# A hybrid decoder layer: the mixers' output product, six of eight contraction tiles as three passes of high and low parts

## The edit

Contraction tiles 2 and 3 stay in f32. For tiles 0, 1, 4, 5, 6 and 7 `w_out` is split once into a high part (twelve ACT copies of 128x512, `w_out_upper`) and a low part in place of the f32 tile (twelve DVE subtractions, `w_out_lower`). The rows of `mix(c)` are split per chunk: the attention's by `attended_upper` and `attended_lower` (128x256), the DeltaNet's by the copy that was there before (it now writes fp32r) and `gated_lower` (128x512, from PSUM). `mix(c)` takes the tiles in the order 2, 3, 0, 1, 4, 5, 6, 7, and waits for the gated rows only at tile 4. Since the high parts of tiles 4 and 5 lie in `DD`, the first half of the gate weights is loaded elsewhere, and of the first expert's tiles 4 and 5 are now the ones loaded later, where 6 and 7 were.

```diff
-        PG = [... for o in (6 * TW, 6 * TW)]
+        PG = [... for o in (4 * TW, 6 * TW)]
...
-        MXB = XA[:, 0:4, :]
+        MIX_SPLITS = 4 + 2 * 6
+        mix_b = [[w_hi[0][:, (2 * c + j) * SEQ:(2 * c + j + 1) * SEQ].rearrange("p (h n) -> p h n", n=P)
+                  for j in range(2)] for c in range(2)]
+        mix_a_hi = [v.rearrange("p (h n) -> p h n", n=P)[:, 0:2, :] for v in (VTR[:, 3, :], S2R[:, 2, :])]
+        MIX_ORDER = (4, 5, 0, 1, 6, 7)
+        DDR = WR[:, 12288:16384].rearrange("p (h c s n) -> p h c s n", h=HB, c=NT, s=2)
+        def w_out_hi(k, half):
+            if k in (4, 5):
+                return DDR[:, 2 * (k - 4) + half, :, 0, :]
+            at = (0, 1, 6, 7).index(k) * FE + half * 512
+            return WR[:, at:at + 512].rearrange("p (c n) -> p c n", n=P)
+        def w_out_part(ring, k, half):
+            at = (2 * KD + k) * FE + half * 512
+            return ring[:, at:at + 512].rearrange("p (c n) -> p c n", n=P)
...
# SyncE: first expert's tiles
-            for k in range(6):
+            for k in (0, 1, 2, 3, 6, 7):
...
-            for k in (6, 7):
+            for k in (4, 5):
...
# TensorE
             def y_transpose(c):
                 pe.wait_ge(y_gated, c + 1)
                 if c:
                     pe.wait_ge(mix_ready, c)
+                    pe.wait_ge(x_lo, 4 + 2 * c)
...
             def mix(c):
...
-                pe.wait_ge(mix_ready, c + 1)
-                for half in range(2):
-                    for k in range(KD):
-                        y = MXA[:, k, s] if k < 4 else MXB[:, k - 4, s]
-                        last = mm(bank[5 + half], y, dn_tile[k][:, half * 512:(half + 1) * 512],
-                                  start=(k == 0), stop=(k == KD - 1))
+                for k in (2, 3, 0, 1, 4, 5, 6, 7):
+                    if k in (2, 3):
+                        for half in range(2):
+                            mm(bank[5 + half], MXA[:, k, s], dn_tile[k][:, half * 512:(half + 1) * 512],
+                               start=(k == 2), stop=False)
+                        continue
+                    if c == 0:
+                        pe.wait_ge(wi_hi, MIX_SPLITS + 2 * MIX_ORDER.index(k) + 2)
+                        pe.wait_ge(wi_lo, MIX_SPLITS + 2 * MIX_ORDER.index(k) + 2)
+                    if k == 0:
+                        pe.wait_ge(x_hi, 4 + c + 1)
+                        pe.wait_ge(x_lo, 4 + 2 * c + 1)
+                    if k == 4:
+                        pe.wait_ge(mix_ready, c + 1)
+                        pe.wait_ge(x_lo, 4 + 2 * c + 2)
+                    if k < 4:
+                        high, low = mix_a_hi[c % 2][:, k, :], MXAR[:, k, s]
+                    else:
+                        high, low = mix_b[c % 2][0][:, k - 4, :], mix_b[c % 2][1][:, k - 4, :]
+                    for y, w in ((high, w_out_hi), (low, w_out_hi), (high, None)):
+                        for half in range(2):
+                            out = bank[5 + half].rearrange("p (c n) -> p c n", n=P)
+                            last = mm(out, y, w(k, half) if w else w_out_part(WR, k, half),
+                                      start=False, stop=(k == KD - 1 and w is None))
...
# ScalarE
+            def w_out_upper(ks):
+                act.wait_ge(ld_wout, 16)
+                for k in ks:
+                    for half in range(2):
+                        A(w_out_hi(k, half), w_out_part(W, k, half), ACT.Copy).then_inc(wi_hi, 1)
+            def attended_upper(c):
+                if c >= 2:
+                    act.wait_ge(mix_mm, c - 1)
+                A(mix_a_hi[c % 2], MXA[:, 0:2, c * P:(c + 1) * P], ACT.Copy).then_inc(x_hi, 1)
...
+            act.wait_ge(inv_a, (LEVELS - 1) * HB)
+            w_out_upper(MIX_ORDER[0:2])
             act.wait_ge(evac_done, 16)
             silu(ZT[:, :, :], 4)
...
+            act.wait_ge(o_evac, HA // 2)
+            attended_upper(0)
+            attended_upper(1)
             scan_evac(0)
             rms(0)
             scan_evac(1)
+            w_out_upper(MIX_ORDER[2:6])
             y_evac_t(0)
...
             x1_evac(0)
+            attended_upper(2)
             y_evac_t(2)
             deviation(1)
             x1_evac(1)
+            attended_upper(3)
             y_evac_t(3)
...
# VectorE
             update_last(3)
+            def w_out_lower(ks):
+                for k in ks:
+                    for half in range(2):
+                        dve.wait_ge(wi_hi, MIX_SPLITS + 2 * MIX_ORDER.index(k) + half + 1)
+                        V.tensor_tensor(w_out_part(WR, k, half), w_out_part(W, k, half),
+                                        w_out_hi(k, half).bitcast(F32), ALU.subtract).then_inc(wi_lo, 1)
+            def attended_lower(c):
+                dve.wait_ge(x_hi, 4 + c + 1)
+                s = slice(c * P, (c + 1) * P)
+                V.tensor_tensor(MXAR[:, 0:2, s], MXA[:, 0:2, s], mix_a_hi[c % 2].bitcast(F32),
+                                ALU.subtract).then_inc(x_lo, 1)
+            def gated_lower(c):
+                dve.wait_ge(mix_ready, c + 1)
+                high, low = mix_b[c % 2]
+                V.tensor_tensor(low, bank[4].rearrange("p (h n) -> p h n", n=P), high.bitcast(F32),
+                                ALU.subtract).then_inc(x_lo, 1)
+            w_out_lower(MIX_ORDER[0:2])
...
             state(0)
+            attended_lower(0)
             y_scale(0)
             state(1)
+            w_out_lower(MIX_ORDER[2:6])
             y_scale(1)
+            gated_lower(0)
             state(2)
+            attended_lower(1)
             residual(0)
+            gated_lower(1)
             y_scale(2)
             residual(1)
+            attended_lower(2)
+            gated_lower(2)
             y_scale(3)
             residual(2)
+            attended_lower(3)
+            gated_lower(3)
             residual(3)
```

More of the change, by code:

```diff
@@ L149, in hybrid_layer @@
         DD = W[:, 12288:16384].rearrange("p (h c s n) -> p h c s n", h=HB, c=NT, s=2)
-        PG = [W[:, o:o + BLK].rearrange("p (k n) -> p k n", k=KD) for o in (6 * TW, 6 * TW)]
+        PG = [W[:, o:o + BLK].rearrange("p (k n) -> p k n", k=KD) for o in (4 * TW, 6 * TW)]
         X1C = W[:, 4 * TW:6 * TW].rearrange("p (k n) -> p k n", k=KD)
@@ L161, in hybrid_layer @@
         ZT = sb("ZT", [P, NT, SEQ])
+        with nc.sbuf_tensor("S2R", [P, 3, SEQ], F32R) as S2R:
+            pass
         S2 = sb("S2", [P, 3, SEQ])
@@ L170, in hybrid_layer @@
             XTL = front.enter_context(nc.sbuf_tensor("XTL", [P, KD, SEQ], F32R))
+            with nc.sbuf_tensor("MXAR", [P, 4, SEQ], F32R) as MXAR:
+                pass
             MXA = sf("MXA", [P, 4, SEQ])
@@ L173, in hybrid_layer @@
             DT = sf("DT", [P, 12, SEQ])
+            with nc.sbuf_tensor("VTR", [P, NT, SEQ], F32R) as VTR:
+                pass
             VT = sf("VT", [P, NT, SEQ])
@@ L798, in mix @@
                 s = slice(c * P, (c + 1) * P)
+                if c:
+                    pe.wait_ge(mix_read, c)
                 if c == 0:
                     pe.wait_ge(ld_wout, 16)
-                else:
-                    pe.wait_ge(mix_read, c)
-                pe.wait_ge(mix_ready, c + 1)
-                for half in range(2):
-                    for k in range(KD):
-                        y = MXA[:, k, s] if k < 4 else MXB[:, k - 4, s]
-                        last = mm(bank[5 + half], y, dn_tile[k][:, half * 512:(half + 1) * 512],
-                                  start=(k == 0), stop=(k == KD - 1))
+                for k in (2, 3, 0, 1, 4, 5, 6, 7):
[22 more added lines that the diff above has]
+                                      start=False, stop=(k == KD - 1 and w is None))
                 last.then_inc(mix_mm, 1)
@@ L1262, in y_evac_t @@
                 act.wait_ge(yt_mm, c + 1)
-                A(MXB[:, :, c * P:(c + 1) * P], bank[4].rearrange("p (h n) -> p h n", n=P),
-                  ACT.Copy).then_inc(mix_ready, 1)
+                A(mix_b[c % 2][0], bank[4].rearrange("p (h n) -> p h n", n=P), ACT.Copy).then_inc(mix_ready, 1)
             def deviation(t, norm=0):
```

## The program it belongs to

```python
hproj = jnp.dot(x, w_in[i])
ya = dilated_attention(qa, ka, va)                    # 512 x 512
yb = gated_deltanet(jnp.concatenate([qb, kb, vb]), zb, bb, ab, ...)   # 512 x 512
mix = jnp.dot(jnp.concatenate([ya, yb], axis=-1), w_out[i])
x = layer_norm(DEEPNORM_ALPHA * x + mix, ln1_g[i], ln1_b[i])
ffn = moe(x, ...)                                     # top 4 of 32 experts
ple = jax.nn.sigmoid(jnp.dot(x, w_ple_gate[i]) + b) * jnp.dot(p[i], w_ple_proj[i])
x = layer_norm(DEEPNORM_ALPHA * x + ffn + ple, ln2_g[i], ln2_b[i])
```

## Baseline

| what | value |
|---|---|
| time, median of 3 runs | 1628.91 us |
| profiled execution, its own time | 1632.25 us |
| its span in the profile | 1630.4 us |
| TensorE matmuls (PE) busy | 1514.5 us (93%) |
| VectorE (DVE) busy | 1307.2 us (80%) |
| ScalarE (ACT) busy | 1055.8 us (65%) |
| GpSimd (POOL) busy | 596.7 us (37%) |
| chain that ended last, by engine | PE 57%, DVE 17%, DMA 13%, issue 8%, ACT 5% |
| chain, share of L807 (the output product) | 3% |
| mean granted TensorE clock | 0.96 |

### One profiled run, no edit

One profiled execution on the slowest core, in us unless ns is written; L12 is line 12 of the kernel. 1 busy time (PEld: TensorE's weight loads), 2 busy tenths in 40 slices (PEclk: granted clock), 3 DMA queues, 4 the chain that ended last, 5 costly groups with the idle time before them and its releaser, 6 DMA issues.

```text
span 1630.4 us, 20539 instructions
## 1 busy us (share of the span) xinstructions
PE 1514.5 (93%) x6772; PEld 1118.4 (69%) x6772; DVE 1307.2 (80%) x1060; ACT 1055.8 (65%) x879; POOL 596.7 (37%) x161
## 2 busy tenths in 40 slices
PE   7989987989898899999989999999899999999987
PEld 6766666964354677777768777677677776777763
DVE  6186655624286899999999998999999999899954
ACT  4154454231114698798887887888778887798743
POOL 0000211000001027866740674467442685157603
PEclk9999998999888899999999999999999999999999
DMA  8230005002239799999999999999999999999943
GB/s 285 83 104 0 1 1 207 0 1 69 90 141 391 291 400 410 402 402 401 405 387 384 407 392 384 393 406 389 373 408 391 401 397 375 396 393 389 409 153 129
DMA packets 98331, 466.41 MB, mean 286 GB/s; under 512 B 13122, under 2 KB 13634, under 8 KB 65092
## 3 DMA queue, kind: packets, MB, share of 16 engines
q1 hardware_dynamic: 91124, 449.10, 69.4%
q0 software_dynamic: 7168, 16.79, 4.2%
HBM read 452.87 MB, written 21.63 MB: 291 GB/s over the span
## 4 chain that ended last, share of the span: by engine, by line
PE 57%; DVE 17%; DMA 13%; issue 8%; ACT 5%; DVEq 0%; SPq 0%; ACTq 0%
DMA W<-in_w_down_dram 13%; PE PS L924 11%; DVE WR L1912 11%; PE PS L976 5%; PE PS L929 5%; PE PS L1000 4%; PE PS L832 3%; PE PS L524 3%; PE PS L807 3%; PE PS L522 3%; PE PS L984 2%; PE PS L569 1%; PE PS L685 1%; ACT QKR L1347 1%; PE PS L696 1%
## 5 line engine op out<-in xcount | busy, mean ns | idle before, releaser
L1912 DVE TENSOR_TENSOR WR<-W,w_hi 128x2048 fp32r<-128x2048 f32 x383 | 854.4, 2280 | 31.9 <-ACT w_hi L1381 31.4
L1381 ACT ACTIVATE w_hi<-W 128x2048 fp32r<-128x2048 f32 x383 | 721.9, 1915 | 128.8 <-PE PS L924 52.6
L2101 POOL COPY g_idx<-slots 128x1 int32 (+1 forms) x16 | 108.5, 6784 | 144.5 <-DMA total_rows<-QK,d_few 79.1
L944 PE MATMUL PS<-WR,xh 128*128 128x512 f32 x512 | 147.4, 410 | 9.0 <-DVE WR L1912 4.1
L2116 POOL DMA_INDIRECT total_rows<-ET,d_idx x16 | 121.1, 7566 | 88.6 <-ACT ET L1364 87.2
L2101 POOL COPY g_few<-slots 64x1 int32 (+1 forms) x16 | 51.3, 3208 | 268.3 <-DMA total_rows<-ET,d_idx 100.0
L939 PE MATMUL PS<-w_hi,xh 128*128 128x512 f32 x512 | 143.1, 402 | 2.5 <-ACT w_hi L1381 2.5
L924 PE MATMUL PS<-w_hi,xh 128*128 128x512 f32 x512 | 139.8, 395 | 0.0
L924 PE MATMUL PS<-w_hi,xl 128*128 128x512 f32 x512 | 137.8, 391 | 0.0
L929 PE MATMUL PS<-WR,xh 128*128 128x512 f32 x512 | 137.4, 390 | 0.0
L944 PEld LDWEIGHTS PS<-WR,xh 128*128 128x128 f32 x512 | 90.7, 189 | 56.8 <-DVE WR L1912 41.0
(11 more groups left out here) (372 smaller groups left out, 2445.8 us busy)
## 6 DMA issues: line engine op xcount, KB each, us to landing
W<-in_w_gate_up_dram SPq DMA_DIRECT2D x256, 1024.0 KB, 19.7
W<-in_w_down_dram SPq DMA_DIRECT2D x128, 1024.0 KB, 20.9
W<-in_w_in_dram SPq DMA_DIRECT2D x6, 2048.0 KB, 9.4
W<-in_w_out_dram SPq DMA_DIRECT2D x1, 4096.0 KB, 13.9
W<-in_w_ple_gate_dram SPq DMA_DIRECT2D x2, 2048.0 KB
XA<-in_xT_dram SPq DMA_DIRECT2D x4, 512.0 KB, 6.9
W<-in_w_in_dram SPq DMA_DIRECT2D x4, 512.0 KB, 7.5
QK<-in_x_dram SPq DMA_DIRECT2D x1, 2048.0 KB, 7.7
```

Of the source, the lines that this page charges most:

```text
L944: last = mm(bank[n], xh[:, k, :], gu_lo[k][:, n * 512:(n + 1) * 512], start=False, stop=(k == KD - 1))
L1381: A(w_hi[k % HI_SLOTS][:, :], raws[k], ACT.Copy).then_inc(hi_ready, 1)
L1912: V.tensor_tensor(lows[k], raws[k], w_hi[k % HI_SLOTS][:, :].bitcast(F32), ALU.subtract).then_inc(lo_ready, 1)
L2101: G.tensor_copy(idx, tokens).then_inc(gi_ready, 1)
```

## On the chip

The kernel needs nearly the same time, 0.33% less.

| | before | changed kernel |
|---|---|---|
| time, median (14 runs each) | 1630.59 us (1621.33 to 1635.55) | 1624.01 us (1620.62 to 1628.95) |
| ratio to before, 95% interval | | 0.9967 [0.9953, 0.9982] |
| profiled execution: time, span | 1632.25 us, 1630.4 us | 1624.52 us, 1622.7 us |

A forecast was written before the change was run, and what follows sets the result against it. The prediction took TensorE to set the end, with the four output products almost bare in the chain of waits. It summed 8.4 + 1.2 - 2.4 = 7.2 us saved, giving 1621.7 us, between 1617 and 1627.

The forecast's parts named there:

- 48 products, 0.175 us saved in each, 8.4 us: Output products: three fp32r passes (0.68 us) replace one f32 product (0.858 us) in twelve of sixteen, four calls; 8.4 us saved.
- Another 1.2 us from the new order of the contraction tiles: Third and fourth output calls: tiles 2, 3, 0, 1 precede the wait for transposed gated rows, saving 1.2 us.
- a way to fail in such a wait: Last three output products: TensorE waits some 3 us in each for the gated rows' low part, behind VectorE's whole residual.
- The recurrence starts 2.4 us later, for four copies stand ahead of the SiLU: ScalarE: four copies wait for the inverse's last first-step product, ahead of table load and SiLU; recurrence about 2.4 us later.
- its worst case: Low-part waits in the output products plus a slower clock after idle time before the recurrence: 2 us lost, 1631 us.
- Eight copies fit into 5.10 us of idle time on ScalarE: ScalarE before its first transposed copy: eight copies of 0.60 us go into 5.10 us idle and fit barely.
- What is taken out moves the rest forward by as much: Transposes, router and first expert wait for the last output product, so time removed there moves them forward equally.

## Afterwards

### Why the prediction was right, and which of its terms were off

The forecast was 7.2 us won, 1621.7 us with a range of 1617 to 1627 us. Measured were 1624.01 us and a gain of 5.4 us by the ratio of the runs (2.9 to 7.7 us). The main cause of the gain is that three fp32r passes cost less on TensorE than the f32 product they replace, and that TensorE was the engine the end waited for. With every copy, subtraction and wait of the change kept and one f32 product put back for the three passes, the four output products took 66.69 us instead of 58.33, and the kernel was slower than before, at a ratio of 1.0038 [1.0019, 1.0056] instead of 0.9967.

**48 products, 0.175 us saved in each, 8.4 us.** Right. In the changed kernel 36 passes take 8.22 us, 0.228 us a pass, as forecast from the expert stage; a call takes 11.66 us where it took 13.73. Putting the f32 products back cost 8.36 us.

**Another 1.2 us from the new order of the contraction tiles.** Right in kind, mis-sized, and partly given back. With the order alone changed and everything in f32, the four products took 65.24 us instead of 67.36 in the trace, a gain of 2.1 us. In the changed kernel some 0.7 us of it are left (the 9.03 us won in the four products less the 8.3 us of the passes), for the third and fourth product wait again, for another engine. Two rows of what TensorE waited for, between 380 and 416 us (in total, times, longest):

```profile
PE PS L859 <- ACT DT L1329: 2.1, 3, 0.7
PE PS L848 <- DVE MXAR L1760: 1.0, 2, 0.5
```

The second row is the low part of the attention's rows, which VectorE forms behind a whole residual and layer norm. It costs 0.49 and 0.48 us. The prediction saw a way to fail in such a wait, for the low part of the gated rows (some 3 us in each of the last three products). TensorE waited for the attention's rows instead, at a sixth of that price and in two products, and no wait for the gated rows' low part shows: the residual and norm ahead of it run for the most part while TensorE works on the transposes and the two f32 tiles (3.44 us).

**The recurrence starts 2.4 us later, for four copies stand ahead of the SiLU.** The mechanism was right, and this is the term that was mis-sized: 3.7 us (8.26 us from the start of the inverse's closing product, the 32 matmuls ahead of the recurrence, to the recurrence; 4.54 before). The line of copies, table load and SiLU on ScalarE left TensorE idle for 2.35 us, about the 2.4 us of the sum. The sum left out that the clock fell behind this gap: the remaining 16 matmuls of the closing product took 3.26 us at a granted clock of 0.58, where the first 16 took 1.95 us at 1.00, and that is the other 1.3 us. The prediction knew a slower clock behind new idle time only as part of its worst case. With the four copies moved behind the first copy of the recurrence, where ScalarE was idle, the recurrence started 4.55 us behind the closing product, and the kernel took 1617.35 us, a ratio of 0.9943 [0.9923, 0.9962].

The Trainium skill, in "TensorE: Matmul & The Clock Gate", section "What's actually happening", says that the clock gate lets through either half or all of the pulses, by how busy the engine has been. The trace agrees: the stretch from 331.78 to 335.10 us, behind the gap, ran at a mean of 0.58, near the lower level (1.2 GHz), and the one ahead of the gap at 1.00 (2.4 GHz). The table load that stood in that line took 1.28 us; "ScalarE activation tables: per-element evaluation and per-set limits", section "What a function is on this engine", of the Trainium skill has 1283 ns for it, and the trace agrees.

**Eight copies fit into 5.10 us of idle time on ScalarE.** Right in the trace of the changed kernel, but with luck: they took 4.26 us together, 0.53 us each instead of 0.60, and 0.94 us stayed idle. VectorE's eight subtractions ended at 352.63 us, well ahead of the first product at 356.07. But the 5.10 us were read where TensorE ran at a granted clock of 0.53, and it ran at 0.52 there in the changed kernel too. In the kernel with the order alone changed, where it ran at 1.00, ScalarE idled only 3.47 us ahead of the same transposed copy:

```profile
341.48 0.60 ACT L1264 ACTIVATE XA<-PS 128x512 f32<-128x512 f32 x1 [3.47 <-PE PS L794]
```

In the changed kernel with its four early copies moved, also at 1.00, the eight copies did not fit and stand in the chain of waits:

```profile
340.33 3.50 ACT WR L1281 x7
...
343.87 0.62 ACT WR L1281
```

From the second chunk's state product to the third's this kernel took 6.90 us, as did the one with the f32 product put back, and the one with the order alone changed took 6.34, all at 1.00. So the eight copies cost 0.56 us where the clock held, and nothing where it fell (7.97 us in the kernel before and in the changed one).

**What is taken out moves the rest forward by as much.** Shown only in part. The next stretch, transposes and the first gate product, took 12.32 us before and after, and the time rose when the f32 product was put back. The 2.1 us that the order alone won in its trace did not show in the runs (ratio 1.0007 [0.999, 1.0024], at most 1.6 us). Behind that next stretch the traces differ by more than instructions explain. The router's 16 products took 10.08 us before and 7.09 us after, at clocks of 0.70 and 1.00; in three variants of the two kernels they took 8.79, 8.67 and 7.09 us, and the slowest variant had the 7.09. So 3.0 of the 7.7 us between the two profiled spans went with the clock of this stretch. Whether the change had a part in that isn't shown: each kernel has one trace, and the two with the four early copies both have the 7.09. The ratio of 14 runs each, 5.4 us, is close to the 5.33 us (3.70 lost, 9.03 won) of the two stretches that were changed, but its interval, 2.9 to 7.7 us, is too wide to confirm the sum.

### What to carry to other kernels

Where an engine sets the end, price a new form of its work by rows of the same form elsewhere in the trace: 0.228 us a pass from the expert stage held in the first product (36 passes in 8.22 us). Price what is put in "gaps" of the other engines by what stands behind it in their order, not by the gap's size: four copies cost 3.7 us ahead of a table load on which the next product hung, and eight of the same kind cost nothing in another place. A gap that was read at a slow clock of the engine beside it is no safe measure either: at full clock it was 3.47 us instead of 5.10, and the same eight copies cost 0.56 us. And compare two traces stretch by stretch between the same marks, for here 3.0 us of the difference between them came from a stretch that ran the same instructions at another clock.

### What the runs showed of the hardware that was not expected

TensorE's clock falls or holds behind the same gap. Ahead of the second chunk's state product TensorE idled 1.96 to 1.97 us in the traces of the kernel before, the changed kernel and three variants of them, for a table load on ScalarE. From about 1 us behind it the kernel before ran 3.6 us at a granted clock of 0.53 (near the lower level, 1.2 GHz of 2.4), and the changed kernel 3.2 us at 0.52. The kernel with the order alone changed, whose instructions up to there are those of the kernel before, ran on at 1.00, and so did the changed kernel with its four early copies moved, and with the f32 product put back, where the clock had fallen to 0.50 ahead of the gap and come back to 1.00. From the stretch of the closing product to the first output product that made 24.90 us in the kernel before and 23.26 us with the order alone changed, for identical work. The wait of the kernel before, and the stretch behind it:

```profile
342.44 1.16 PE L779 MATMUL PS<-XA,W 128*128 128x128 f32 x8 [1.96 <-ACT XA L1248]
...
343.40:347.00 3.60, 3.60 (x20) 3.60 (x20) 1.12 (x4) 0.00 (x0) 1.27 (x1) 0.53 0.02 5
```

And those of the kernel with the order alone changed:

```profile
338.06 1.16 PE L779 MATMUL PS<-XA,W 128*128 128x128 f32 x8 [1.96 <-ACT XA L1249]
...
339.00:343.00 4.00, 4.00 (x38) 4.00 (x37) 1.12 (x4) 1.46 (x7) 1.27 (x1) 1.00 0.01 4
```

TensorE ran the same instructions ahead of both, at 1.00. Here such a gap was a risk of some 1.6 us more, and one trace doesn't tell whether a change brought it.
